# Dense layer: the tokens as the stationary operand of gate and up

**Trace summary.** One profiled execution on the slowest core, in us unless ns is written; L12 is line 12 of the kernel. 1 busy time (PEld: TensorE's weight loads), 2 busy tenths in 40 slices (PEclk: granted clock), 3 DMA queues, 4 the chain that ended last, 5 costly groups with the idle time before them and its releaser, 6 DMA issues.

```text
span 1462.5 us, 22264 instructions
## 1 busy us (share of the span) xinstructions
PE 1425.3 (97%) x8381; PEld 1203.0 (82%) x8381; DVE 1179.8 (81%) x1183; ACT 884.9 (61%) x879; POOL 138.6 (9%) x198
## 2 busy tenths in 40 slices
PE   6999999999999999999999999999999999999997
PEld 5788888999988888888878888888888888888885
DVE  7898886567457597876888888889889888898896
ACT  5234754444334345654777777777777776777774
POOL 2900100000000000101860000000000000000100
PEclk9899999999999999999999999999999999999998
DMA  6444335577454453444799999999999999999993
GB/s 254 137 148 174 136 152 216 195 258 252 149 180 173 163 197 122 153 174 173 316 422 356 415 355 390 398 358 407 370 383 396 359 397 386 369 392 364 406 395 144
DMA packets 94231, 408.87 MB, mean 280 GB/s; under 512 B 28753, under 2 KB 43217, under 8 KB 47698
## 3 DMA queue, kind: packets, MB, share of 16 engines
q1 hardware_dynamic: 75824, 391.28, 69.1%
q10 hardware_dynamic: 17186, 12.45, 2.6%
q0 software_dynamic: 1152, 4.19, 0.7%
HBM read 390.98 MB, written 14.16 MB: 277 GB/s over the span
## 4 chain that ended last, share of the span: by engine, by line
PE 85%; DVE 6%; ACT 3%; SPq 2%; DMA 2%; issue 1%; POOL 0%; POOLq 0%; ACTq 0%; DVEq 0%
PE psum L1898 26%; PE psum L1900 26%; PE psum L1899 26%; PE psum L1914 3%; DVE w_lo L600 2%; SPq L689 1%; DMA w_raw<-in_stream 1%; ACT w_hi L594 1%; SPq L698 1%; PE psum L2010 1%; PE psum L1965 1%; PE psum L1947 1%; ACT prob L1104 0%; PE psum L2222 0%; PE psum L1940 0%
## 5 line engine op out<-in xcount | busy, mean ns | idle before, releaser
L600 DVE TENSOR_TENSOR w_lo<-w_raw,w_hi 128x2048 fp32r<-128x2048 f32 x267 | 608.9, 2295 | 134.5 <-ACT w_hi L594 133.2
L594 ACT ACTIVATE w_hi<-w_raw 128x2048 fp32r<-128x2048 f32 x267 | 510.0, 1915 | 267.0 <-PE psum L1900 207.7
L1898 PE MATMUL psum<-w_hi,hsT_hi 128*128 128x512 f32 x448 | 176.0, 393 | 0.8 <-DVE hsT_lo L1789 0.8
L1900 PE MATMUL psum<-w_lo,hsT_hi 128*128 128x512 f32 x448 | 174.5, 390 | 0.0
L1899 PE MATMUL psum<-w_hi,hsT_lo 128*128 128x512 f32 x448 | 174.3, 389 | 0.0
L1898 PE MATMUL psum<-w_hi,hT_hi 128*128 128x512 f32 x384 | 156.3, 407 | 7.9 <-DVE w_lo L600 6.5
L1900 PE MATMUL psum<-w_lo,hT_hi 128*128 128x512 f32 x384 | 151.3, 394 | 0.0
L1899 PE MATMUL psum<-w_hi,hT_lo 128*128 128x512 f32 x384 | 151.1, 394 | 0.0
L600 DVE TENSOR_TENSOR w_lo_more<-w_raw,w_hi_more 128x2048 fp32r<-128x2048 f32 x56 | 128.2, 2290 | 26.4 <-ACT w_hi_more L594 25.0
L1898 PE MATMUL psum<-hT_hi,w_hi 128*128 128x256 f32 x416 | 117.7, 283 | 3.4 <-DVE act_ff L1677 3.2
L594 ACT ACTIVATE w_hi_more<-w_raw 128x2048 fp32r<-128x2048 f32 x56 | 107.2, 1914 | 22.5 <-DMA w_raw<-in_stream 14.1
(11 more groups left out here) (421 smaller groups left out, 2648.9 us busy)
## 6 DMA issues: line engine op xcount, KB each, us to landing
w_raw<-in_stream SPq DMA_DIRECT2D x323, 1024.0 KB, 7.0
w_raw_more<-in_stream SPq DMA_DIRECT2D x40, 1024.0 KB, 7.9
h_rows<-one_row ACTq DMA_DIRECT2D x10, 512.0 KB, 6.4
round_rows<-h_rows SPq DMA_DIRECT2D x7, 512.0 KB, 8.0
y_rows<-y_slots ACTq DMA_DIRECT2D x7, 512.0 KB, 9.9
y_rows<-one_row ACTq DMA_DIRECT2D x4, 512.0 KB, 6.4
gain_row<-in_gain_rows SPq DMA_DIRECT2D x3, 512.0 KB
x_tok<-in_x SPq DMA_DIRECT2D x1, 1024.0 KB, 5.1
```

The source lines that it names most:

```text
L594: nc.scalar.activation(split_of(seg, i)[0], raw_of(seg, i), ACT.Copy).then_inc(s_hi, 1)
L600: nc.vector.tensor_tensor(l_, raw_of(seg, i), h.bitcast(F32), ALU.subtract).then_inc(s_lo, 1)
L1898: mm(out, lh, rh, start=start, stop=False)
L1900: return mm(out, lh, rl, start=False, stop=stop)
```

**Timings so far.**

| | before |
|---|---|
| median of 3 runs | 1469.57 us |
| profiled execution | 1464.46 us |
| its span | 1462.5 us |
| PE busy | 1425.3 us (97%) |
| DVE busy | 1179.8 us (81%) |
| ACT busy | 884.9 us (61%) |
| PE share of the chain that ended last | 85% |
| granted TensorE clock | 0.993 of full |

**Computes.**

```python
def swiglu(h, wg, wu, wd):
    return (jax.nn.silu(h @ wg) * (h @ wu)) @ wd

def reference(...):
    ...
        x = x + m @ w_out[l]

        h = rms_norm(x, ffn_norm[l])
        if l % 2 == 0:
            i = l // 2
            f = swiglu(h, dense_w_gate[i], dense_w_up[i], dense_w_down[i])
        else:
            ...
        x = x + f
```

**Change tried.** Gate and up are made with the tokens stationary: for each half of the tokens (q), the transposed tokens (`hTh[:, k, tk]`, 128 x 128) are loaded and the weights move (256 columns). A bank then holds gate and up of one token half side by side, with the tokens on the partitions. Silu and the act product are made in two halves. As down needs D_FF on the partitions, the act product of a tile is transposed by TensorE (`turn2`, four transposes) between the two token halves of the down products of the tile before; for tile 0 it comes in the middle of gate and up of tile 1. The high and low parts of the act product are taken from PSUM. The transposes of the second token half of the norm come after gate's products of the first token half, and there are fewer idle products. The split of up's slot stands behind the silu and the act product in ScalarE's and VectorE's order; the split of tile 0's up slot stands ahead of the norm's second half.

```diff
@@ order of the transposes @@
+        TR.append((0, "aT", 0))
+        for _j in range(NJ):
+            TR += [(1, _w, _h) for _w, _h in FFN_SETUP.get(_j, ([], []))[0]]
+            if _j < NJ - 1:
+                TR.append((0, "aT", _j + 1))
+            TR += [(1, _w, _h) for _w, _h in FFN_SETUP.get(_j, ([], []))[1]]
...
@@ ScalarE @@
+                if l == 0:
+                    split_ahead(act_split, act, seg, SEG - 1)
                 norm_hi(l, 1, [2, 3])
...
                 if l == 0:
-                    split_ahead(act_split, act, seg, SEG - 1)
                     for j in range(NJ):
                         if j < NJ - 1:
                             split_ahead(act_split, act, 1, FFN_AT["g", j + 1] - AHEAD)
-                            split_ahead(act_split, act, 1, FFN_AT["u", j + 1] - AHEAD)
-                        act.wait_ge(*used(1, FFN_AT["g", j]))
+                        act.wait_ge(s_gu0, j + 1)
+                        if j:
+                            act.wait_ge(s_act0, j)
+                        nc.scalar.activation(sg[:, 0:FB], bank(gate_bank(j))[:, 0:FB], ACT.Silu).then_inc(s_sg0, 1)
+                        act.wait_ge(s_gu, j + 1)
                         if j:
                             act.wait_ge(s_act, j)
-                        nc.scalar.activation(sg[:, :], bank(gate_bank(j)), ACT.Silu).then_inc(s_sg, 1)
+                        nc.scalar.activation(sg[:, FB:2 * FB], bank(gate_bank(j) + 1)[:, 0:FB], ACT.Silu).then_inc(s_sg, 1)
+                        if j < NJ - 1:
+                            split_ahead(act_split, act, 1, FFN_AT["u", j + 1] - AHEAD)
...
-                        act.wait_ge(s_act, j + 1)
-                        nc.scalar.activation(aTh[:, j % 2], act_t[:, :].rearrange("p (k n) -> p k n", k=2),
+                        n = TR_AT[0, "aT", j]
+                        act.wait_ge(s_tr, n + 1)
+                        nc.scalar.activation(aTh[:, j % 2], bank(4 + n % 2).rearrange("p (k n) -> p k n", k=2),
                                              ACT.Copy).then_inc(s_thi, 1)
...
@@ VectorE @@
                 row_scale(n, 1)
+                if l == 0:
+                    split_ahead(dve_split, dve, seg, SEG - 1)
                 for g in (2, 3):
                     norm_lo(l, 1, g)
...
                 if l == 0:
-                    split_ahead(dve_split, dve, seg, SEG - 1)
                     for j in range(NJ):
                         if j < NJ - 1:
                             split_ahead(dve_split, dve, 1, FFN_AT["g", j + 1] - AHEAD)
+                        dve.wait_ge(s_sg0, j + 1)
+                        if j:
+                            dve.wait_ge(s_tr, TR_AT[0, "aT", j - 1] + 1)
+                        V.tensor_tensor(act_t[:, 0:FB], sg[:, 0:FB], bank(gate_bank(j))[:, FB:2 * FB], ALU.mult).then_inc(s_act0, 1)
+                        dve.wait_ge(s_sg, j + 1)
+                        V.tensor_tensor(act_t[:, FB:2 * FB], sg[:, FB:2 * FB], bank(gate_bank(j) + 1)[:, FB:2 * FB], ALU.mult).then_inc(s_act, 1)
+                        if j < NJ - 1:
                             split_ahead(dve_split, dve, 1, FFN_AT["u", j + 1] - AHEAD)
-                        dve.wait_ge(s_sg, j + 1)
-                        dve.wait_ge(s_gu, j + 1)
-                        if j:
-                            dve.wait_ge(s_alo, j)
-                        V.tensor_tensor(act_t[:, :], sg[:, :], bank(gate_bank(j) + 1), ALU.mult).then_inc(s_act, 1)
...
@@ TensorE @@
                 if l == 0:
-                    idle_products(48, b=1)
-                    to_T(l, "h2", 2 * l + 1, [2, 3])
-                    idle_products(16)
+                    idle_products(4, b=1)
...
+                    def turn2(j):
+
+                        b = tr_bank(TR_AT[0, "aT", j])
+                        pe.wait_ge(s_act, j + 1)
+                        transposes(b, [act_t[:, q * FB + k * P:q * FB + (k + 1) * P] for k in range(2) for q in range(NT)])
+
                     def gate_up2(j):
 
-                        for n, what in enumerate("gu"):
-                            i_ = FFN_AT[what, j]
+                        for q in range(NT):
+                            tk = slice(q * P, (q + 1) * P)
                             if j:
-                                pe.wait_ge(s_act, j)
-                            pe.wait_ge(s_lo, nslot(1, i_) + 1)
-                            H, L = parts(1, i_, KD)
-                            for c in range(2):
-                                cs = slice(c * P, (c + 1) * P)
+                                pe.wait_ge(s_act if q else s_act0, j)
+                            if (j, q) == (1, 1):
+                                turn2(0)
+                            for n, what in enumerate("gu"):
+                                i_ = FFN_AT[what, j]
+                                if (j, q, n) == (0, 0, 1):
+                                    to_T(0, "h2", 1, [2, 3])
+                                    idle_products(16, b=1)
+                                pe.wait_ge(s_lo, nslot(1, i_) + 1)
+                                H, L = parts(1, i_, KD)
                                 for k in range(KD):
-                                    if (j, n, c, k % 4) == (0, 0, 0, 0):
-
-                                        pe.wait_ge(*freed(TR_AT[0, "h2", 2 + k // 4]))
-                                    i = mm3(bank(gate_bank(j) + n)[:, c * SEQ:(c + 1) * SEQ], H[:, k, cs], L[:, k, cs],
-                                            hTh[:, k, :], hTl[:, k, :], start=(k == 0 and c == 0),
-                                            stop=(k == KD - 1 and c == 1))
-                            i.then_inc(s_gu if n else s_used, 1)
+                                    if j == 0 and n == 0 and k % 4 == 0:
+                                        pe.wait_ge(*freed(TR_AT[0, "h2", 2 * q + k // 4]))
+                                    i = mm3(bank(gate_bank(j) + q)[:, n * FB:(n + 1) * FB], hTh[:, k, tk], hTl[:, k, tk],
+                                            H[:, k, :], L[:, k, :], start=(k == 0 and n == 0), stop=(k == KD - 1 and n == 1))
+                                if q:
+                                    i.then_inc(s_gu if n else s_used, 1)
+                                elif n:
+                                    i.then_inc(s_gu0, 1)
...
-                        pe.wait_ge(s_alo, j + 1)
+                        pe.wait_ge(*freed(TR_AT[0, "aT", j]))
...
                         for q in range(NT):
+                            if q and j < NJ - 1:
+                                turn2(j + 1)
...
```

More of the change, by code:

```diff
@@ L184 @@
     if _l == 0:
-        TR += [(1, _w, _h) for _j in FFN_SETUP for _part in FFN_SETUP[_j] for _w, _h in _part]
+        TR.append((0, "aT", 0))
[4 more added lines that the diff above has]
+            TR += [(1, _w, _h) for _w, _h in FFN_SETUP.get(_j, ([], []))[1]]
     TR += [] if _l == 0 else [(1, "logits", 0), (1, "places", 0)]
@@ L467, in trunk @@
         s_m = sem("m_ready")
-        s_alo = sem("actT_lo_ready")
+        s_gu0, s_sg0, s_act0 = sem("first_tile_written"), sem("first_tile_silu"), sem("first_tile_act")
         s_gu, s_sg, s_act = sem("gate_up_written"), sem("silu_ready"), sem("act_ready")
@@ L1690, in _ @@
                         dve.wait_ge(s_thi, thi[0])
-                        V.tensor_tensor(aTl[:, j % 2].rearrange("p k n -> p (k n)"), act_t[:, :],
+                        n = TR_AT[0, "aT", j]
+                        V.tensor_tensor(aTl[:, j % 2].rearrange("p k n -> p (k n)"), bank(4 + n % 2),
                                         aTh[:, j % 2].rearrange("p k n -> p (k n)").bitcast(F32),
-                                        ALU.subtract).then_inc(s_alo, 1)
+                                        ALU.subtract).then_inc(s_trf[n % 2], 1)
                     split_ahead(dve_split, dve, 1, SEG - 2)
```

**Predicted.** TensorE was taken to set the dense layer's pace. Transposes +4.9, bubble -2.3, act wait -1.4, up split +1.8 and act halves +1.0 summed to +4.0 us: 1473.6, rounded to 1473 us, range 1466 to 1481.

**Effect.** The edit cost 0.6% of the run time.

The changed kernel took 1475.69 us, the median of 7 runs (1472.79 to 1478.64); the kernel before, run beside it, took 1465.69 us, the median of 7 (1463.12 to 1470.46). The ratio is 1.006, with a 95% interval of 1.004 to 1.0081: 8.8 us slower by the ratio, between 5.9 and 11.9 (the two medians differ by 10.0).

A forecast was written before the change was run, and what follows sets the result against it.

The forecast's parts named there:

- within 0.5%: Whole kernel: time changes by no more than the 0.5% bound, forecast 1473 us; chance 0.74, slower 0.19, faster 0.07.
- Pace and swapped operands: Dense layer: TensorE sets the pace, 100% busy; swapping operands changes no product count, 256-column products stay at 118 ns each.
- The way to 1480 us: Dense layer, strongest way to the other side: products with weights moving run 5% slower, +6 us more; slower had chance 0.19.
- Four transposes per tile: TensorE's path in the dense layer: four added transposes, about 0.11 us each, 0.45 us per tile, 4.9 us in all.
- The hand-over: Layer start: gate's first half fills part of the bubble, 2.3 us saved; products wait about 1.8 us for tile 1's up split.
- 1.4 us back from the waits for the act product: Second tile: the first act product no longer holds it; of PE's 3.2 us wait for act, twice, 1.4 us comes back.
- 0.1 us per tile for TensorE waiting on the act halves: Other tiles, middle of down: act halves ready just before their transposes; 0.1 us allowed each, 1.0 us in all.
- The rest of the old waits for act comes from VectorE's table work and returns as a wait: Act waits, 3.2 us: beyond the 1.4 us gained, the rest comes from VectorE's late setup and returns before the transposes.
- The list of new waits: Dense layer: 1.8 us once for tile 1's up split behind the second silu, and 1.0 us for act halves elsewhere.

**Why the prediction was right in part and wrong in part.**

The forecast was 1473 us, 3.4 over the first median of the kernel before (1469.57, from 3 runs), from a sum of +4.0, with "within 0.5%" as the likeliest outcome. Measured were 1475.69 us and +0.6% (0.4 to 0.81%), 8.8 us. The time lay in the range of 1466 to 1481, but the measured change lies just above the 0.5% of the likeliest outcome and is about twice the +4.0. That 1473 came as near as 2.7 us to the time is in part luck: the first median of the kernel before was 3.9 us above its median beside the changed kernel (1465.69).

**The main cause.** Most of the loss is one wait that the forecast did not have, and the lower clock after it. The act product is now transposed through the two PSUM banks that the second layer's table transposes also take by turns. The last table group had to wait 4.8 us for a bank that VectorE freed late. With only those table transposes moved to the next tile the wait was gone and the kernel took 1468.88 us in place of 1475.69; with only that wait put into the kernel before, it became 0.42% slower (0.25 to 0.59), 6.2 us.

**Pace and swapped operands: right.** The forecast held TensorE to be the limit and the 256-column products to cost the same either way round, 118 ns apart. A steady tile took 16.77 us before and 17.20 after, and the new transposes are the 0.43 between them. (The forecast's 17.65 us per tile was the mean over all tiles, with the table groups and the second wait for act in it.) The three groups of 352 such products were busy 99.5, 99.2 and 99.0 us before and 99.4, 98.9 and 98.8 us after. The way to 1480 us, products 5% slower with weights moving, did not happen.

**Four transposes per tile: right.** Forecast 0.45 us per tile, 4.9 in all; measured 0.43 per tile, 4.7 in all. With every act product transposed twice, the second set of four added 0.42 per tile. The Trainium skill, in "TensorE: Matmul & The Clock Gate", section "Part 4: PE-mode transpose", gives about 275 ns for one of 128x128 in bfloat16 in a kernel. The trace has a median of 272 ns for the new ones, in float32, which agrees. In a row of four they stand 0.11 us apart, and it is the distance that counts.

**The hand-over: right.** Forecast were 2.3 us saved ahead of the layer and 1.8 paid for the up weights of tile 1, because ScalarE's second silu stands before their split, and 1.4 us back from the waits for the act product. Only 0.8 of these 1.4 could come here: the 3.2 us that TensorE waited for act are the total of two waits, 0.8 us at 273 us and 2.4 at 418. With 0.8 the sum is -1.3; from the last sum of the mixer to the split of the down weights of tile 4 the rows give -1.65, transposes taken out, and the wait for up was 1.9 us.

**0.1 us per tile for TensorE waiting on the act halves, 1.0 in all: too much.** In the changed kernel from 290 to 350 us TensorE was busy 60.00 of 60.00 us. The 1.0 us of this term was not there.

**The rest of the old waits for act comes from VectorE's table work and returns as a wait: this step failed.** Of the 3.2 us the forecast counted only 1.4 as gained. But the kernel before's second wait, 2.4 us, had nothing to do with VectorE's tables: it came at 418 us, from a weight load that SyncE issued only after 20 small copies (13.9 us of issuing). It did not return, and with the 1.7 us of lower clock behind it the changed kernel gained 4.1 us here. It gained the same with the table transposes moved, so without the new wait. (That the gain comes from the later release of the gate slot is argued from the rows; no run isolated it. With only the new wait put into the kernel before, that stretch got shorter too, by 2.9 us, so the load's place in time is a part of it.)

**The list of new waits: this step failed.** The forecast looked for new waits in the silu, the act product and the splits, all visible in the diff of each engine. The one that cost most, 4.8 us before the last table group, was not among them. The list of transposes, the first hunk of the diff, puts the act products between the table groups; there one reads which earlier group each one needs freed.

**The clock: missing from the sum.** The changed kernel lost 5.1 us to 1.2 GHz in the layer and the kernel before 1.7. Of the 5.1, 1.7 came at the end of the wait and right behind it in one profile and 3.4 in the other (0.7 of these while TensorE still stood). The rest came at small products some 35 us later, in both. It was also there when only the wait was put into the kernel before and when the wait was filled with idle products, and absent in both profiles of the kernel before and in the one with the table transposes moved. So it goes with the wait; how it does is not shown.

In sum: -1.65 at the start, 4.73 of transposes, 6.07 and 3.19 with the wait and the clock, -4.14 from the late load, +0.56 in the last tile and +0.05 elsewhere make 8.8 us, which is the timed difference by the ratio. The two failed steps, a wait not seen and a gain not counted, had opposite signs and hid part of each other. How much of the changed kernel's loss is left without the wait, the timing puts at 1.0 to 5.9 us, and the layer's stretch in one profile at nothing; that is not settled.

**What to carry to other kernels.**

When a change sends new work through a rotating pair of buffers, write down for every user of the pair whose release it needs, and what the releasing engine has to do first in its own order: a user that has nothing to do with the change may be the one that waits. Look up where in time a wait of the old kernel lies, and what released it, before saying that it stays or goes. A hole of several microseconds in TensorE's stream is priced as the hole and the lower clock behind it, and idle products can keep the clock if a bank is free for them.

**What the hardware showed that was not expected.**

The granted clock fell to 1.2 GHz at 401.4 us while TensorE issued small products without a gap: 128 products of 64x16 from 398.3 us, about 30 ns apart at first, with dense 256-column products before them. The same products after the same dense ones kept 2.4 GHz in three profiles (both of the kernel before, and the one with the table transposes moved) and lost it in the five others. In those five, the 4.8 us wait, empty or filled with idle products, stood some 35 us earlier and the small products began later in the execution. Which of the two matters, no run tells. By the granted clock it cost 1.7 us in four of the five, and 3.4 in the first profile of the changed kernel.

76 idle products of 128 columns in bfloat16, 56 ns apart (4.42 us for all), held the granted clock at 2.4 GHz through the wait, where the empty wait had let it fall before it ended in both profiles of the changed kernel.
